# A hybrid decoder trunk on eight cores: token lists from one-hot products, row buffers cleared by ScalarE, attention sums inverted by VectorE

### What does the change do?

- The scatters, `tokd`, `SR`, `ZI`, the filling of `tokd`, the gather `TB` and its transposes are gone. `pool_out` is gone: POOL has no work in the out stage.
- `dve_plan` now splits each token's rank into a block number `kb` and a place in the block `kp` (rounding by adding and taking away 12582912), finds the token's block among the 96 (`be`), and builds two tables: `OH`, 128 x 128 for each of 64 columns of tokens, one where the place is equal (8 VectorE instructions of 1024 elements), and `RV`, 128 x 96 for each, holding 4096 minus the token number where the block is equal (64 instructions of 96 elements). PE multiplies OH by RV, 64 fp32 products of 128 x 128 by 128 x 96 added up in one bank (`ids`); 4096 minus the result is `XI`. Both tables lie over the last five weight buffers.
- The plan's part for the weights, now `dve_weights`, runs in the middle of these (after n = 31); the sums for `SD`, which came after `XI`, now come before the tables.
- DVE clears `XG[0]` alone, in the plan; ScalarE copies it to the other 11.
- In the attention, step "sum" is a VectorE reciprocal from PSUM to SBUF in place of the copy, "inv" is gone, and "norm" follows in the same slot of the order, one item after the last product instead of five.
- The setup gets one constant more (`iota`, 128 x 128) and two small VectorE instructions for `TV`, 4096 minus the token number.

```diff
@@ pool @@
-            if s == "out":
-                self.pool_out(e, b, n)
-                continue
...
@@ sp_setup @@
-        e.wait_ge(*self.T.at("zi"))
-        zero = self.tokd.rearrange("(k p f) o -> k p (f o)", k=8, p=128)
-        for k in range(8):
-            e.dma_start(out=zero[k], in_=self.ZI[:]).then_inc(*dma("tok_zero", *([("tok0",)] if k == 7 else [])))
...
@@ attn_order @@
                     late.append((n + 1, "sum", h, qt))
-                    late.append((n + 3, "inv", h, qt))
-                    late.append((n + 5, "norm", h, qt))
+                    late.append((n + 1, "norm", h, qt))
@@ act_attn @@
-            if kind == "inv":
...
-                e.activation(out=r, in_=r, func=AF.Ln).then_inc(*inc("attn_act", ("lns", b, h, qt)))
-                e.wait_ge(*at("lns", b, h, qt))
-                e.activation(out=r, in_=r, func=AF.Exp, scale=-1.0).then_inc(*inc("attn_act", ("inv", b, h, qt)))
@@ dve_attn @@
-                v.tensor_copy(out=self.m_n[qt % 2][half, :], in_=self.R_o.bank(("o", b, h, qt))[other, :]).then_inc(*inc("attn_dve", ("sum", b, h, qt)))
+                v.reciprocal(out=self.m_n[qt % 2][half, :], in_=self.R_o.bank(("o", b, h, qt))[other, :]).then_inc(*inc("attn_dve", ("inv", b, h, qt)))
@@ pool_out @@
-            for n in range(8 * G, 8 * G + 8):
-                e.indirect_dma_start(out=self.tokd[:, :], out_offset=bass.IndirectOffsetOnAxis(ap=self.SR[:, n:n + 1], axis=0),
-                                     in_=self.TID[:, n // 2:n // 2 + 1], in_offset=None).then_inc(*self.T.dma("tok_scatter", ("tok", n)))
@@ pool_experts @@
-        e.wait_ge(*at("tok", 63))
-        e.wait_ge(*at("TR"))
-        e.indirect_dma_start(out=self.TB[:], ...
@@ pe_experts @@
+        pt = self.take(e, self.R_xt, ("ids",))
+        for n in range(64):
+            if n % 8 == 0:
+                e.wait_ge(*at("oh", n))
+            if n % 4 == 0:
+                e.wait_ge(*at("rv", n))
...
+            ins = e.matmul(out=pt[:, 0:96], lhsT=self.OH[:, n * 128:(n + 1) * 128], rhs=self.RV[:, n * 96:(n + 1) * 96], start=n == 0, stop=n == 63)
+        ins.then_inc(*inc("exp_pe", ("ids",)))
@@ act_experts @@
+        e.wait_ge(*at("xg0"))
+        for x in self.XG[1:]:
+            ins = e.activation(out=x[:], in_=self.XG[0][:], func=AF.Copy)
+        ins.then_inc(*inc("exp_act", ("xgz",)))
@@ dve_plan @@
+        OH = self.OH[:].rearrange("p (n x) -> p n x", n=64)
+        for n in range(64):
+            if n % 8 == 0:
+                v.tensor_tensor(out=OH[:, n:n + 8, :], in0=c["iota"][:].unsqueeze(1).broadcast_to([128, 8, 128]), in1=kp[:, n:n + 8].unsqueeze(2).broadcast_to([128, 8, 128]), op=ALU.is_equal).then_inc(
+                    *inc("plan_dve", ("oh", n)))
+            ins = v.tensor_scalar(out=self.RV[:, n * 96:(n + 1) * 96], in0=c["iota"][:, 0:96], scalar1=be[:, n:n + 1], scalar2=self.TV[:, n // 2:n // 2 + 1], op0=ALU.is_equal, op1=ALU.mult)
+            if n % 4 == 3:
+                ins.then_inc(*inc("plan_dve", ("rv", n - 3)))
+            if n == 31:
+                self.dve_weights(v)
...
+        v.tensor_scalar(out=self.XI[:], in0=self.R_xt.bank(("ids",))[:, 0:96], scalar1=-1.0, scalar2=float(NB * T), op0=ALU.mult, op1=ALU.add).then_inc(*inc("plan_dve", ("XI",), ("free", "xt", ("ids",))))
@@ dve_experts @@
-        for x in self.XG:
-            ins = v.memset(x[:], 0.0)
-        ins.then_inc(*inc("exp_dve", ("xgz",)))
```

More of the change, by code:

```diff
@@ L460, in pool @@
             self.enter(e, n)
-            if s == "out":
-                self.pool_out(e, b, n)
-                continue
-            {"norm": self.pool_norm, "rwkv": self.pool_rwkv, "lat": self.pool_lat, "attn": self.pool_attn, "gate": self.pool_gate,
+            {"norm": self.pool_norm, "rwkv": self.pool_rwkv, "lat": self.pool_lat, "attn": self.pool_attn, "gate": self.pool_gate, "out": self.none,
              "experts": self.pool_experts, "final": self.pool_final}[s](e, b)
-            if s != "out":
-                e.drain().then_inc(*self.T.inc("end_pool", ("end", "pool", n)))
+            e.drain().then_inc(*self.T.inc("end_pool", ("end", "pool", n)))
     def sp(self, e):
@@ L500, in dve_setup @@
         inc, at, c = self.T.inc, self.T.at, self.c
-        v.memset(self.ZI[:], NB * T).then_inc(*inc("setup_dve", ("zi",)))
         v.memset(self.eps[:], 1e-6)
@@ L506, in dve_setup @@
         v.wait_ge(*at("consts"))
+        v.tensor_copy(out=self.TV[:], in_=self.TID[:]).then_inc(*inc("setup_dve", ("tv",)))
+        v.wait_ge(*at("tv"))
+        v.tensor_scalar(out=self.TV[:], in0=self.TV[:], scalar1=-1.0, scalar2=float(NB * T), op0=ALU.mult, op1=ALU.add)
         v.tensor_copy(out=self.idb[:], in_=c["ident"][:])
@@ L1850, in pe_experts @@
         e.matmul(out=pt[:, 0:32], lhsT=ones[:], rhs=self.MS[:], start=True, stop=True).then_inc(*inc("exp_pe", ("cnt",)))
-        pt = self.take(e, self.R_py, ("bc",))
-        e.wait_ge(*at("dg"))
-        e.matmul(out=pt[:, 0:96], lhsT=ones[:], rhs=self.dg[:], start=True, stop=True).then_inc(*inc("exp_pe", ("bc",)))
-        pt = self.take(e, self.R_xt, ("TBt",))
-        e.wait_ge(*at("TBf"))
-        e.transpose(out=pt[:, 0:128], in_=self.TBf[:], identity=self.c["ident"][:]).then_inc(*inc("exp_pe", ("TBt",)))
+        pt = self.take(e, self.R_xt, ("ids",))
[4 more added lines that the diff above has]
+                e.wait_ge(*at("rv", n))
+            if n == 40:
+                pb = self.take(e, self.R_py, ("bc",))
+                e.wait_ge(*at("dg"))
+                e.matmul(out=pb[:, 0:96], lhsT=ones[:], rhs=self.dg[:], start=True, stop=True).then_inc(*inc("exp_pe", ("bc",)))
+            ins = e.matmul(out=pt[:, 0:96], lhsT=self.OH[:, n * 128:(n + 1) * 128], rhs=self.RV[:, n * 96:(n + 1) * 96], start=n == 0, stop=n == 63)
+        ins.then_inc(*inc("exp_pe", ("ids",)))
         def tokens(s):
@@ L1930, in dve_plan @@
         own, nb, en, ct, po, pc = c["own"], self.nb, self.en, self.ct, self.po, self.pc
+        kb, kp, be = self.kb, self.kp, self.be
+        MAGIC = 12582912.0
+        v.tensor_scalar(out=kb[:], in0=self.SRf[:], scalar1=1.0 / 128, scalar2=-63.5 / 128, op0=ALU.mult, op1=ALU.add).then_inc(*inc("plan_dve", ("kb0",)))
+        v.wait_ge(*at("kb0"))
+        v.tensor_scalar_add(out=kb[:], in0=kb[:], scalar1=MAGIC).then_inc(*inc("plan_dve", ("kb1",)))
+        v.wait_ge(*at("kb1"))
+        v.tensor_scalar_add(out=kb[:], in0=kb[:], scalar1=-MAGIC).then_inc(*inc("plan_dve", ("kb",)))
+        v.wait_ge(*at("kb"))
+        v.scalar_tensor_tensor(out=kp[:], in0=kb[:], scalar=-128.0, in1=self.SRf[:], op0=ALU.mult, op1=ALU.add).then_inc(*inc("plan_dve", ("kp",)))
+        v.memset(self.XG[0][:], 0.0).then_inc(*inc("plan_dve", ("xg0",)))
         v.wait_ge(*at("cnt"))
@@ L1940, in dve_plan @@
         v.wait_ge(*at("en"))
+        v.tensor_tensor(out=po[:, 160:192], in0=en[:], in1=nb[:], op=ALU.subtract).then_inc(*inc("plan_dve", ("st",)))
+        v.wait_ge(*at("st"))
+        v.scalar_tensor_tensor(out=po[:, 192:224], in0=c["eid"][:], scalar=-32.0, in1=po[:, 160:192], op0=ALU.mult, op1=ALU.add).then_inc(*inc("plan_dve", ("bs",)))
+        v.wait_ge(*at("bs"))
+        spv = self.sp_[:].rearrange("p (n x) -> p n x", n=64)
+        v.tensor_tensor(out=spv, in0=self.EQ[:].rearrange("p (n x) -> p n x", n=64), in1=po[:, 192:224].unsqueeze(1).broadcast_to([128, 64, 32]), op=ALU.mult).then_inc(*inc("plan_dve", ("spd",)))
@@ new lines, in dve_plan @@
+        v.wait_ge(*at("spd"))
+        v.reduce_sum(out=self.sb[:], in_=spv, axis=AX.X).then_inc(*inc("plan_dve", ("sbd",)))
+        v.wait_ge(*at("sbd"))
+        v.wait_ge(*at("kp"))
+        v.tensor_tensor(out=be[:], in0=self.sb[:], in1=kb[:], op=ALU.add).then_inc(*inc("plan_dve", ("be",)))
+        v.wait_ge(*at("be"))
+        v.scalar_tensor_tensor(out=self.SD[:], in0=be[:], scalar=128.0, in1=kp[:], op0=ALU.mult, op1=ALU.add).then_inc(*inc("plan_dve", ("SD",)))
+        OH = self.OH[:].rearrange("p (n x) -> p n x", n=64)
@@ new lines, in dve_plan, with dve_weights @@
+        v.wait_ge(*at("bc"))
+        v.tensor_scalar(out=self.WI[:], in0=self.R_py.bank(("bc",))[:, 0:96], scalar1=own[:, 0:1], scalar2=None, op0=ALU.add).then_inc(*inc("plan_dve", ("WI",), ("free", "py", ("bc",))))
+        v.wait_ge(*at("ids"))
+        v.tensor_scalar(out=self.XI[:], in0=self.R_xt.bank(("ids",))[:, 0:96], scalar1=-1.0, scalar2=float(NB * T), op0=ALU.mult, op1=ALU.add).then_inc(*inc("plan_dve", ("XI",), ("free", "xt", ("ids",))))
+    def dve_weights(self, v):
+        inc, at, c = self.T.inc, self.T.at, self.c
+        own, nb, en, po, pc = c["own"], self.nb, self.en, self.po, self.pc
```

59 lines of the change are left out of this document (13 added, 46 removed).

### What did one profiled run look like?

The page is one execution under the profiler, slowest core; times in us unless marked ns, Lnnn a source line. Parts: engine busy times, 40 slices in busy tenths (PEclk is TensorE's granted clock), DMA queues, the critical chain, the costliest instruction groups (busy, mean ns, idle before and its releaser), DMA issues.

```text
span 3212.7 us, 69665 instructions; the slowest of 8 cores (3166.2 to 3212.7 us)
## 1 busy us (share of the span) xinstructions
PE 2289.7 (71%) x22823; PEld 1189.8 (37%) x22823; DVE 1551.6 (48%) x2751; ACT 1492.1 (46%) x2858; POOL 748.5 (23%) x1037
## 2 busy tenths in 40 slices
PE   3677777668889996267777765888899827888800
PEld 2344444423334442134444442333344313444400
DVE  4555656534333444354656553433334452434468
ACT  3545455325884342244545442488534303545433
POOL 1233322101000102212332321000010224545254
PEclk9888788679999998567878776999999867999955
DMA  9333332122005439743252212200443879866589
GB/s 173 47 54 58 51 61 42 22 34 25 7 3 94 40 114 118 90 74 61 41 81 42 54 29 34 22 7 5 84 40 81 130 72 332 274 207 228 199 266 336
DMA packets 179046, 300.01 MB, mean 93 GB/s; under 512 B 115464, under 2 KB 124296, under 8 KB 172432
## 3 DMA queue, kind: packets, MB, share of 16 engines
q0 software_dynamic: 129728, 173.91, 28.4%
q1 hardware_dynamic: 48976, 121.64, 15.7%
HBM read 408.47 MB, written 117.74 MB: 164 GB/s over the span
## 4 chain that ended last, share of the span: by engine, by line
PE 53%; DMA 13%; issue 11%; DVE 11%; ACT 7%; POOLq 2%; POOL 2%; SPq 1%; DVEq 1%; ACTq 0%; another core or an unknown queue 0%; PEldq 0%
PE ps L1493 7%; PE ps L707 6%; DMA e_W<-wbf,e_WI 5%; PE ps L1406 4%; PE ps L1395 4%; DMA h2s<-g_hb 4%; PE ps L1872 3%; DMA e_XA<-x1s 2%; POOLq L467 2%; PE ps L1215 2%; PE ps L1575 2%; PE ps L1503 2%; PE ps L1498 2%; PE ps L1895 2%; PE ps L767 1%
## 5 line engine op out<-in xcount | busy, mean ns | idle before, releaser
L1417 ACT ACTIVATE ma_PT<-ps 128x512 bf16<-128x512 f32 (+3 forms) x640 | 290.5, 539 | 65.6 <-PE ps L1397 41.2
L1406 PE MATMUL ps<-ma_PT,ma_V 128*128 128x512 bf16 (+3 forms) x640 | 225.2, 355 | 70.1 <-ACT ma_PT L1417 53.6
L707 PE MATMUL ps<-p_hT,r_wrkv 128*128 128x512 bf16 x768 | 247.3, 481 | 3.7 <-DVE r_zk L1040 3.7
L1493 PE MATMUL ps<-p_hT,gw_wg 128*128 128x512 bf16 x1024 | 234.8, 383 | 7.4 <-DVEq L455 7.4
L1872 PE MATMUL ps<-e_W,e_XT 128*128 128x512 bf16 x760 | 196.7, 406 | 59.7 <-DMA e_W<-wbf,e_WI 49.4
L1395 PE MATMUL ps<-ma_QT,ma_KT 128*128 128x512 bf16 (+3 forms) x640 | 221.4, 353 | 0.3
L1534 DVE SCALAR_TENSOR_TENSOR g_t<-g_t,ps 128x512 f32<-128x512 f32 x128 | 88.1, 688 | 200.6 <-PE ps L1498 185.8
L1521 ACT ACTIVATE g_t<-ps 128x512 f32<-128x512 f32 x128 | 76.5, 598 | 216.5 <-PE ps L1493 216.5
L2006 DVE CAST e_Y<-ps 128x512 bf16<-128x512 f32 x95 | 65.7, 692 | 210.0 <-PE ps L1895 154.6
L626 POOL TENSOR_TENSOR r_S<-r_tmp,r_GC 128x128 f32<-128x128 f32 x128 | 52.1, 407 | 421.8 <-DVE r_tmp L1172 369.0
L1493 PEld LDWEIGHTS ps<-p_hT,gw_wg 128*128 128x128 bf16 x1024 | 100.9, 99 | 130.6 <-issue 12.2
(11 more groups left out here) (325 smaller groups left out, 5637.9 us busy)
## 6 DMA issues: line engine op xcount, KB each, us to landing
wbf<-w_all POOLq DMA_DIRECT2D x32, 1536.0 KB, 12.9
ysd<-e_Y SPq DMA_DIRECT2D x95, 256.0 KB
gx_x<-x SPq DMA_DIRECT2D x32, 512.0 KB, 5.7
x1s<-o_acc SPq DMA_DIRECT2D x32, 512.0 KB
e_XA<-x1s SPq DMA_DIRECT2D x32, 512.0 KB, 13.3
out<-f_OT SPq DMA_DIRECT2D x32, 512.0 KB
gx_ax<-x SPq DMA_DIRECT2D x16, 512.0 KB, 14.9
a_x<-x SPq DMA_DIRECT2D x16, 512.0 KB, 14.2
```

The lines of the kernel that those rows point to most:

```text
L707: ins = e.matmul(out=pt[:, :], lhsT=w[:, c, :], rhs=hTv[:, c, tt * 512:(tt + 1) * 512], start=c == 0, stop=c == 7)
L1406: e.matmul(out=po[:, c0:512], lhsT=V[:, kb, h // 2, h % 2 * 64:h % 2 * 64 + 128], rhs=self.PT[n % NPT][:, c0:512], start=kb == 0, stop=kb ...
L1417: e.activation(out=self.PT[n % NPT][:, c0:512], in_=self.R_s.bank(("s", b, n))[:, c0:512], func=AF.Exp, scale=ATT_SCALE).then_inc(*inc("at ...
L1493: ins = e.matmul(out=pt[:, :], lhsT=w[:, c, :], rhs=hTv[:, c, sl], start=c == 0, stop=c == 7)
```

### How fast was the old version?

| what | us |
|---|---|
| median of three runs | 3250.51 (3219.64 to 3262.14) |
| the profiled execution | 3214.25 |
| its span on the slowest core, core 5 | 3212.7 |
| spans of the eight cores | 3166.2 to 3212.7 |
| granted TensorE clock, mean | 0.831 to 0.846 |
| busy on core 5: PE, DVE, ACT, POOL | 2289.7, 1551.6, 1492.1, 748.5 |

### What was expected?

No engine bounds the whole; stages run one after another, each with its own limit. -50 - 16 + 8 - 3 - 32 = -93 us from 3250.5 gives 3158, taken as 3155; own range 3120 to 3190, all cases 3090 to 3213.

### Did it help?

The edit saved 2.9% of the run time.

The changed kernel takes **0.9712 of the time before, 95% interval 0.9645 to 0.978**, and on another chip, run again beside the experiments, 0.9657 (0.9614 to 0.97). The profiled execution takes 3104.35 us, its slowest core 3102.8, against 3214.25 and 3212.7: 110 us less, where the sum said 93. Six of the changed kernel's ten timed executions were disturbed, with the cores of one half of the chip slower and over 1.5% above its fastest; they put its median at 3181.83 us beside 3222.36 of before, and all ratios and times compared from here on leave such executions out.

The account below looks back on a forecast made before the run.

Parts of the forecast that it names:

- Scatters, out 0 and norm 1: Out of sequence 0, norm of sequence 1: without 4-byte scatters transfers speed up, -50 us, between -25 and -56.
- no PE wait over 4 us: Out stage, ahead of L1610's counterpart: a sign that the scatters had slowed the transfers.
- Rival B: Out and norm: transfers slow from each tile's 768 KB of writes by eight cores; -37 us, time 3213; chance 0.08.
- Out 1: Out stage of sequence 1, scatters gone: 150.6 to 135 us, -16, between -7 and -20.
- The plan: Plan stage: clears and gather `TB` removed, table work added; +8 us, between -2 and +26.
- E: Plan: the products of the tables run one by one, +26 us instead of +8; time 3173; chance 0.05.
- The attention: Both attention stages, reciprocal replacing copy, Ln and Exp: -2.0 us a head, 16 heads, -32 us.
- R: Attention: price of one VectorE reciprocal of 64 x 512, not in the trace; taken as 3.0 us.
- The other 2.1 of the 4.4 us a head are exponentials held up by Ln and Exp; these go.: Attention, PE's waits on ScalarE: 2.1 us a head vanish, beside 0.25 won at the handover.
- A: Attention: reciprocal makes eight passes over each element, 4.4 us, so attention gains 0; time 3187; chance 0.18.
- C: Attention: DVE becomes the bound, slower than before if the reciprocal exceeds 5.6 us; at 8, time 3400; chance 0.04.
- D: Attention: reciprocal costs only 0.69 us, like the copy it replaces; time 3123; chance 0.13.

Follow-up runs that it names:

- scatter_4b: Changed kernel with the 64 scatters of 128 4-byte entries put back, read by nobody, array not filled: 0.991 of the kernel before; out 0 157.9 us, norm 1 69.5.
- copy_early: Changed kernel, attention with the old copy, Ln, Exp and product, all in the slot after the last values' product: 201.4 and 201.3 us a stage, 3087.66 us in all.
- scalar_late: Changed kernel, attention without copy or reciprocal, Ln reading the bank, in the old slots 3 and 5: 223.9 and 224.4 us a stage, 3129.79 us in all.
- only_reciprocal: Kernel before with the attention's reciprocal alone, scatters and lists as before: 0.9959 of the kernel before (0.9915 to 1.0002), attention 213.0 and 212.5 us.

### Why the prediction held, and where it did not

The forecast, 3155 of 3250.5 us, is a ratio of 0.971, and 0.9712 was measured; of the cases it is the forecast's own that came about, though not with all of its terms. The agreement in the third digit is luck: the same program on another chip gave 0.9657, and 22 us came from stages that the sum left as they were. Step by step:

- **Scatters, out 0 and norm 1**: -50 said, -54.2 measured on core 5 and -54.8 on the mean of the cores, inside -25 to -56. Out 0 was to be 135 and is 131.8; norm 1 was to be 40 and is 37.0. The split into 37 and 13 holds on core 5 alone (39.8 and 14.4; on the mean 24.0 and 30.8). The sign "no PE wait over 4 us" missed: 5.77 and 8.89 stand at the third and fourth group, as 5.78 and 9.21 did before. The experiments show the step's premise, but not its wording: "8192 writes of 4 bytes" were at fault neither by number nor by size alone, but by lying side by side. Rival B, other writes, falls with `scatter_4b`.
- **Out 1**: -16 said; on core 5 it went from 150.3 to 134.1 us, -16.2; on the mean of the cores -12.1.
- **The plan**: +8 said, +9.7 measured on core 5 (31.3 to 41.0), +7.2 on the mean. The term that was too small is `RV`: eight in 2.00 us are 0.25 each, not 0.18, so 64 of them are 4 to 5 us dearer; other small terms were too large. The row that I priced it by was one of 0.27 us standing alone, and how far apart such instructions start in a row was a guess. The products kept pace, so E didn't happen.
- **The setup**: -3 said, -2.5 measured.
- **The attention**: -32 said, -18.7 measured; the term was mis-sized. A head was to gain 0.25 at the hand-over and 2.1 at the exponentials, and to lose 0.4 at the queries and keys. Measured in PE's waits: it loses 0.1 at the hand-over (17.6 to 18.4 over 8 heads), gains 2.1 at the exponentials (17.1 to 0.2) and loses 0.9 at the queries and keys (3.0 to 10.5). The first miss is R, 3.355 us and not 3.0: a reciprocal and a copy that both have 8 elements can't tell a fixed cost from a slope, and the other reading that I worked out, "6.1 ns and 3.3", was the right one. The second is how long DVE's longer work keeps the banks of queries and keys. Together a head takes 26.1 us (850.52 to 876.67 in the chain) where 25.1 was forecast.
- **"The other 2.1 of the 4.4 us a head are exponentials held up by Ln and Exp; these go."** That came true to the tenth, and it isn't the whole story of the stage. What the prediction didn't price as a step of its own is the order. `copy_early` keeps Ln and Exp and is 11 us a stage faster than the reciprocal: the move of the old instructions into slot 1 gives 20 us a stage, by a shorter hand-over (17.6 to 9.8), half of the exponentials' waits (17.1 to 8.5) and a clock of 1.00. `scalar_late` keeps them in the late slots and is slower than before. So of the 26.7 us "<-ACT" in the earlier trace rows only some 17 were ScalarE's work ahead of an exponential; the rest stood at the hand-over, where the exponential and the bank come back at nearly the same time (the product ends at 907.78 in the earlier trace rows, PE goes on at 908.03).
- **A**, eight passes of 1.04 ns an element, falls: 6.25 ns are six of them. The Trainium skill (VectorE: DVE Perf Modes, "First, the fixed hardware budget") gives the divide a repeat count of 8; by that reading R would be an estimated 4.4 us, and the measured 3.355 decides. C and D, R over 5.6 and R of 0.69, fall with the same row.
- **What wasn't forecast**: 22 us in stages that the change leaves alone, which the sum put at nothing. Part is the scatter of executions: the experts' blocks of one and the same program took 399.6 and 407.0 us in two runs. But over the profiled runs there is an order in it. In the eleven with the new lists the second rwkv and latents take 677 to 681 us (once 684) and the blocks 400 to 407; in the two with the old ones, `before` and `only_reciprocal`, 684 and 684, 408 and 410. The first rwkv and latents take 682 to 686 against 690 and 686. So some 4 to 6 us of each may well be the lists' doing; how is open. The attention fell 13 us short and these stages gave 22, so two errors of opposite sign met. The 36 us by which the median of before stood above its profiled execution, and which I carried over, were scatter: the executions of the changed kernel that count lie at 3108 to 3143 us, below 3155.

### What carries over to other kernels?

When a wait is "ended by" an engine, ask in which slot of the written order the awaited operation stands, and not only how long it takes: moving the old instructions forward gave 20 us a stage, replacing them 9. Then add the waits up by the place of the instruction in the order, as one group's sum can hold two causes. A transfer can be slow because of writes that carry a thousandth of the bytes; look at what else is under way when the rate falls, and don't let several DMAs write 4-byte entries next to each other. Price an unknown operation with two rows of very different widths, or give both readings the same weight.
